# The low part of a weight tile, made by GpSimd in two operations of half the columns

### What is the reference?

```python
for l in range(DEPTH):                      # 2 layers, D_MODEL 1024, D_FF 2816
    h = rmsnorm(x, g_mix[l])
    qa, ka, va, cq, ckv, kpe, ga, gb = jnp.split(h @ w_in[l], SPLIT_IDX, axis=-1)
    ...                                     # windowed attention -> oa, latent attention -> ob
    mixed = jax.nn.sigmoid(ga) * (oa @ w_oa[l]) + jax.nn.sigmoid(gb) * (ob @ w_ob[l])
    x = x + mixed @ w_out[l]
    h = rmsnorm(x, g_ffn[l])
    x = x + (jax.nn.silu(h @ w_gate[l]) * (h @ w_up[l])) @ w_down[l]
```

### What was edited?

In both helpers that make low parts, the one subtraction over all columns becomes two, each over half of them; the semaphore counts after the second. `KH * P` is 512, `KD * P` is 1024.

```diff
@@ def lows(first, count)
-                        pool.tensor_tensor(w_lo[:, s, :], w_raw[:, s, :], w_hi[:, s, :], ALU.subtract).then_inc(s_w_lo, 1)
+                        for a, b in ((0, KH * P), (KH * P, KD * P)):
+                            ins = pool.tensor_tensor(w_lo[:, s, a:b], w_raw[:, s, a:b], w_hi[:, s, a:b], ALU.subtract)
+                        ins.then_inc(s_w_lo, 1)
@@ def low(n, cols=KD * P, tiles_done=None)
-                pool.tensor_tensor(w_lo[:, n % 2, 0:cols], w_raw[:, n % 2, 0:cols], w_hi[:, n % 2, 0:cols],
-                                   ALU.subtract).then_inc(s_w_lo, 1)
+                for a, b in ((0, cols // 2), (cols // 2, cols)):
+                    ins = pool.tensor_tensor(w_lo[:, n % 2, a:b], w_raw[:, n % 2, a:b], w_hi[:, n % 2, a:b], ALU.subtract)
+                ins.then_inc(s_w_lo, 1)
```

### What does the profiler show before the change?

The page is one execution under the profiler, slowest core; times in us unless marked ns, Lnnn a source line. Parts: engine busy times, 40 slices in busy tenths (PEclk is TensorE's granted clock), DMA queues, the critical chain, the costliest instruction groups (busy, mean ns, idle before and its releaser), DMA issues.

```text
span 1824.0 us, 31441 instructions
## 1 busy us (share of the span) xinstructions
PE 1771.6 (97%) x12122; PEld 1697.2 (93%) x12122; DVE 1046.9 (57%) x1590; ACT 704.1 (39%) x1401; POOL 616.0 (34%) x345
## 2 busy tenths in 40 slices
PE   7999999999999999999999999999999999999997
PEld 7988887999989999999999888789999999999997
DVE  5564455475773745647546444556758555647464
ACT  5254345313432433324432634443234333334243
POOL 1322321133344444534333233112332443534432
PEclk9999999999999999999999999999999999999999
DMA  5233523342123131321222234143321231321212
GB/s 166 87 113 109 145 76 99 129 166 72 66 75 99 59 104 53 104 86 62 68 92 70 76 124 130 64 136 129 137 77 62 78 104 51 104 81 64 98 53 87
DMA packets 63787, 171.24 MB, mean 94 GB/s; under 512 B 8120, under 2 KB 13912, under 8 KB 63512
## 3 DMA queue, kind: packets, MB, share of 16 engines
q1 hardware_dynamic: 62808, 167.73, 28.1%
q10 hardware_dynamic: 864, 1.97, 0.3%
HBM read 151.03 MB, written 19.43 MB: 93 GB/s over the span
## 4 chain that ended last, share of the span: by engine, by line
PE 84%; DVE 7%; ACT 4%; issue 2%; DMA 1%; POOL 1%; SPq 0%; POOLq 0%; DVEq 0%; ACTq 0%
PE acc L1518 36%; PE acc L1359 12%; PE acc L1599 11%; PE psU L1599 9%; PE psS L1599 3%; PE acc L1464 2%; PE psU L1310 1%; PE psU L1324 1%; DMA w_raw<-in_w 1%; PE acc L1289 1%; PE psU L1339 1%; PE acc L1554 1%; ACT w_hi L767 1%; POOL w_lo L703 1%; DVE four L2039 1%
## 5 line engine op out<-in xcount | busy, mean ns | idle before, releaser
L703 POOL TENSOR_TENSOR w_lo<-w_raw,w_hi 128x1024 fp32r<-128x1024 f32 x102 | 248.3, 2435 | 679.7 <-ACT w_hi L767 679.7
L767 ACT ACTIVATE w_hi<-w_raw 128x1024 fp32r<-128x1024 f32 (+2 forms) x194 | 174.0, 898 | 427.0 <-PE acc L1518 386.3
L711 POOL TENSOR_TENSOR w_lo<-w_raw,w_hi 128x512 fp32r<-128x512 f32 (+2 forms) x92 | 143.0, 1555 | 330.4 <-ACT w_hi L767 330.4
L2333 DVE TENSOR_TENSOR xT<-acc,xT 128x640 f32<-128x640 f32 x88 | 72.6, 825 | 199.4 <-PE acc L1518 197.1
L730 POOL TENSOR_TENSOR s_raw<-w_raw 128x512 f32<-128x512 f32 x72 | 106.2, 1475 | 158.5 <-DVE s_lo L1996 110.4
L1518 PE MATMUL acc<-act_hi,w_hi 128*128 128x320 f32 x654 | 149.9, 310 | 4.9 <-DVE act_lo L2045 4.8
L1518 PE MATMUL acc<-act_lo,w_hi 128*128 128x320 f32 x654 | 148.9, 308 | 0.0
L1518 PE MATMUL acc<-act_hi,w_lo 128*128 128x320 f32 x654 | 148.8, 308 | 0.0
L787 ACT ACTIVATE s_hi<-s_raw 128x512 fp32r<-128x512 f32 x144 | 90.2, 627 | 147.7 <-POOL s_raw L730 55.0
L1359 PE MATMUL acc<-h_hi,w_hi 128*128 128x320 f32 x512 | 139.0, 353 | 1.5 <-DVE gate L1976 1.2
L1996 DVE TENSOR_TENSOR s_lo<-s_raw,s_hi 128x512 fp32r<-128x512 f32 x144 | 112.1, 793 | 47.9 <-ACT s_hi L787 47.2
(11 more groups left out here) (347 smaller groups left out, 4695.8 us busy)
## 6 DMA issues: line engine op xcount, KB each, us to landing
w_raw<-in_w SPq DMA_DIRECT2D x116, 512.0 KB, 3.5
w_raw<-in_w_pairs SPq DMA_DIRECT2D x72, 512.0 KB, 3.4
w_raw<-in_w SPq DMA_DIRECT2D x48, 256.0 KB, 2.6
gates<-gate SPq DMA_DIRECT2D x32, 320.0 KB, 2.2
tmp<-gates SPq DMA_DIRECT2D x32, 320.0 KB, 3.2
w_raw<-in_w SPq DMA_DIRECT2D x32, 320.0 KB, 2.7
cb_t<-in_cb_t SPq DMA_DIRECT2D x16, 256.0 KB, 3.0
cb_v<-in_cb_v SPq DMA_DIRECT2D x16, 256.0 KB, 2.8
```

Of the source, the lines that this page charges most:

```text
L703: pool.tensor_tensor(w_lo[:, s, :], w_raw[:, s, :], w_hi[:, s, :], ALU.subtract).then_inc(s_w_lo, 1)
L711: pool.tensor_tensor(w_lo[:, n % 2, 0:cols], w_raw[:, n % 2, 0:cols], w_hi[:, n % 2, 0:cols], ALU.subtract).then_inc(s_w_lo, 1)
L767: act.activation(w_hi[:, slot, 0:cols], w_raw[:, slot, 0:cols], ACT.Copy).then_inc(s_w_hi, 1)
L2333: then(evac, dve.tensor_tensor(two(xT[:, c, :]), acc2(m), two(xT[:, c, :]), ALU.add), alone=g is None and c == KD - 1)
```

### How long did it take before?

| | |
|---|---|
| median of 3 runs | 1826.62 us (1825.9 to 1828.09) |
| the profiled execution | 1825.76 us, span 1824.0 us |
| busy: PE, DVE, ACT, POOL | 1771.6, 1046.9, 704.1, 616.0 us |
| chain that ended last: PE, DVE, ACT, POOL | 84%, 7%, 4%, 1% |
| low part of 1024 columns (lines 703, 711) | 102 at 2435 ns, 12 at 2560 ns |
| low part of 640 and of 512 columns (line 711) | 32 at 1566 ns, 48 at 1296 ns |
| VectorE's scaling of probabilities (line 1961) on the chain, above 1.5 us | 1.81, 1.61, 1.75, 1.52 us |
| VectorE's product `four` (line 2039) on the chain, above 1.5 us | 8 times, 1.66 to 1.85 us |
| PE waits for `act_lo` (line 2045) | 8 times, 4.8 us |
| VectorE busy from 480 to 504 us (the network's lead) | 22.85 of 24 us |

### What was predicted before the run?

TensorE, busy 97% of the span, was taken to bound the kernel. Gains of 3 us (attention) and 4.5 us (down passes) minus 1.5 us of costs made 6 us less: 1820.6 us, between 1815.5 and 1827.

### Did it help?

The kernel needs nearly the same time, 0.35% less.

With all low parts made in halves the kernel takes 1820.95 us (median of 17 runs, 1815.99 to 1824.21); before took 1827.06 us in the same comparison (17 runs, 1825.9 to 1829.8). The ratio is 0.9965, its 95% interval 0.9958 to 0.9972: 5 to 8 us less. The profiled execution took 1820.74 us, its span 1818.9 against 1824.0 us.

What follows compares the result with a forecast made beforehand.

Steps and rivals of the forecast that it cites:

- VectorE gets its turn between two GpSimd operations: Wherever a low part holds VectorE: the held operation goes after the first half; attention's scaling at 240.74 ends 1.1 us earlier.
- Down passes, 4.5 us from eight waits: Starts of down passes: the held product of the FFN halves ends 0.6 us earlier; eight such waits give 4.5 us.
- Attention, 3 us from four holds: Attention: four holds of VectorE on the chain, counted at 0.8 us each after what TensorE does meanwhile, give 3 us.
- The lead, nothing, as the second half takes the turn back: FFN's lead, where VectorE is saturated: the second half takes the turn back from it, so no gain is counted.
- Costs, 1.5 us, 0.2 on each of seven low parts: Low parts on the chain: two halves take 2.59 us against 2.39 whole, 0.2 us on some seven, 1.5 us lost.

Runs made afterwards that it cites:

- the plain tiles alone halved: Only the 102 low parts of 1024 columns in the first helper halved, against the kernel before: 1821.94 us against 1826.97, ratio 0.9978.

### Why was the prediction right in its sum, and where its terms were off?

The prediction was 1820.6 us, a sum of 3 us gained in attention, 4.5 at the starts of down passes, nothing in the lead of the feed-forward network, and 1.5 lost on longer low parts. The kernel took 1820.95 us. The main cause is the predicted one: a VectorE operation that is held by GpSimd's subtraction goes on at the boundary between the two halves. It is shown by the smallest piece of the change: with only the second low part of each down pass halved, 10 of 194, the stages of the down passes gained 4.2 us, the same as in the full change; with those ten in quarters they gained 5.0, the held product of the two network halves lasting 1.65, 1.09 and 0.83 us with no, one and three boundaries.

- **VectorE gets its turn between two GpSimd operations.** Right. A scaling held by a whole low part ended 0.15 us after it and lasted 1.88 us; with halves it ended 0.15 us after the first half and lasted 0.78 us. The Trainium skill, "SBUF — State Buffer", section "Who interferes with whom", says that the port pair the two engines share is held for a whole instruction by the one that has it. The traces agree: the 0.15 us behind one GpSimd operation are the same, whichever its length.
- **Down passes, 4.5 us from eight waits.** Right in the main: 4.2 us between the two traces. Six of the eight waits of TensorE for the low part of the activations (`act_lo`) were of 0.74 us and fell to 0.19; the other two, in the first pass of each layer, were of only 0.15 us, and went.
- **Attention, 3 us from four holds.** Too much: 2.3 us. Two of the four gave about 1 us each, where TensorE's wait of 0.9 to 1.0 us vanished. At the other two, TensorE had no such wait to lose: the hold at 240 us brought under 0.2 us, and the second half held the next scaling for half a microsecond.
- **The lead, nothing, as the second half takes the turn back.** This step failed: the stage gained 0.9 us in each layer, and 1.0 us in each with only the lead's 12 low parts halved. In one place the second half does take the turn back: two of VectorE's low parts (`t_lo`, at 497 us) last 3.87 us together with halves and without. But at 482 us the held `t_lo` fell from 3.04 to 1.92 us, and the VectorE operation behind it, which takes one operand from PSUM, lasted 0.81 us beside the second half, as it did before: there was nothing to take back. TensorE's wait for the result of VectorE that follows fell from 2.8 to 2.0 us.
- **Costs, 1.5 us, 0.2 on each of seven low parts.** Near in the sum (1.8 us), wrong in its make-up. Where GpSimd is alone, two halves cost 0.14 us more (2.54 against 2.40 us at 355 us). Where VectorE takes its turn in between, they cost 0.7 to 0.8 us (3.12 against 2.42 at 347 us; 2.38 against 1.57 in the first layer's last down pass, where TensorE waits). The stages in which the full change lost add up to 1.8 us (0.5 up to the merges, 1.3 in the last down passes), without the input projection and the end.
- **The end.** In the profiled execution 1.1 us more were lost over the last eight matmuls, whose clock had a mean of 0.62 instead of 1.00. Kernels that change nothing there show the same 1.1 us.

So 4.2 + 2.3 + 1.8 - 1.8 = 6.5 us stand against a forecast of 6. That the sum came out so near is in part luck: the overrated gains in attention (0.7 us) and the down passes (0.3) and the underrated costs (0.3) were balanced by the 1.8 us of the lead that was left out. The profiled execution as a whole gained 5.0 us, as 1.1 went at the end and 0.4 in the stages up to the input projection, which differ as much in kernels that change nothing there; the medians differ by 6.1.

What the 102 plain tiles add to the median stays open. By stage they give between nothing and 1.8 us: attention gained 2.3 and the way to the merge lost 0.5 in the full change; with the plain tiles alone halved these were 2.3 and 0.6, with 1.7 more lost in the stages up to the input projection. But that kernel's median was 5.0 us below the kernel before. Its profiled execution gained 4.8 us by a turn that VectorE won in the lead, as it did in 4 of the 16 passes through the lead in eight traces; in three of these four the lead's low parts were whole. Whether halved plain tiles make that more frequent isn't shown, nor how much of the 6.1 us of the full change came that way: in its own profiled execution VectorE lost both turns.

### What carries over to other kernels?

In this kernel a GpSimd operation held a VectorE operation to its end, and the hold shows as a longer VectorE operation, not as idle time: compare an operation's longest with its shortest duration (0.34 against 1.88 us for the same scaling). Not every VectorE operation is held: the one that took an operand from PSUM lasted 0.81 us with GpSimd working beside it and without. Cut only the GpSimd operations during which a VectorE operation is held that someone waits for; here 10 of 194 gave 4.2 us. Leave those whole that TensorE itself waits for: a boundary at which a VectorE operation waits lets it in ahead of the rest, 0.7 to 0.8 us each time here.

### What did the runs show of the hardware that was not expected?

Who has the turn next can be undecided: with whole low parts and the same 0.25 us between their starts, GpSimd's low part went first in 7 passes through the lead and VectorE's next `t_lo` in 3. In the lead this alone moves the kernel by 4.8 to 5.1 us. Where VectorE lost (12 of all 16 passes), TensorE waited 2.8 us for it (2.0 with halves), and in 11 of the 12 its granted clock fell after the wait, in the kernel before to a mean of 0.76 over the 7 us in which the wait lies, against 1.00 where VectorE won. The one pass in which the clock stayed at 1.00 shows that the fall cost nothing of its own: TensorE lost as much in its next wait for VectorE, 2.0 us instead of 0.5. The turn is worth as much as most of what was measured here. That may be why the parts of the change, timed one by one, don't add up to the whole (4.7, 5.0 and 1.2 us less for the ten low parts, the plain tiles and the lead, against 6.1), while the traces agree stage by stage: 4.2 us in the down passes with the ten alone and with everything halved, 1.0 and 0.9 us in each layer's lead.
